# Order of the first transfers, a third slot for x, and an order of its own for head 0 in a two-layer decoder trunk

**Profiler page.** The page is one execution under the profiler, slowest core; times in us unless marked ns, Lnnn a source line. Parts: engine busy times, 40 slices in busy tenths (PEclk is TensorE's granted clock), DMA queues, the critical chain, the costliest instruction groups (busy, mean ns, idle before and its releaser), DMA issues.

```text
span 1312.9 us, 29215 instructions; the slowest of 8 cores (1301.3 to 1312.9 us)
## 1 busy us (share of the span) xinstructions
PE 1174.8 (89%) x9320; PEld 656.0 (50%) x9320; DVE 856.4 (65%) x1488; ACT 719.3 (55%) x1231; POOL 665.2 (51%) x520
## 2 busy tenths in 40 slices
PE   0279999999999999999689999999999999969995
PEld 0136656666666666665535546444444444434442
DVE  0137777777777877777637764476767676765775
ACT  1256767777777677777316554555555555531222
POOL 1025776777766677777737763122212122113877
PEclk9989999999999999999879999999999999998998
DMA  8914444443330122132445551131212103020453
GB/s 180 248 53 66 66 66 66 66 65 60 50 53 17 21 34 34 34 50 34 82 127 161 150 173 48 29 69 33 39 28 39 28 8 74 1 81 17 160 156 117
DMA packets 21604, 94.66 MB, mean 72 GB/s; under 512 B 3280, under 2 KB 3536, under 8 KB 17744
## 3 DMA queue, kind: packets, MB, share of 16 engines
q0 software_dynamic: 9792, 47.32, 22.0%
q1 hardware_dynamic: 11664, 45.48, 10.4%
HBM read 123.33 MB, written 16.78 MB: 107 GB/s over the span
## 4 chain that ended last, share of the span: by engine, by line
PE 55%; ACT 11%; DVE 10%; issue 10%; DMA 8%; POOL 5%; ACTq 0%; DVEq 0%; POOLq 0%; SPq 0%
PE pair L696 11%; PE pair L518 9%; PE pair L505 7%; ACT sb_arena L1044 7%; PE pair L544 7%; PE pair L529 7%; DVE sb_arena L1272 3%; DMA sb_oT<-ada_w 3%; DVE sb_arena L1280 3%; DMA sb_arena<-x 3%; ACT sb_arena L1023 2%; PE bank L557 2%; PE bank L599 1%; DMA sb_arena<-hg_w_out 1%; PE pair L781 1%
## 5 line engine op out<-in xcount | busy, mean ns | idle before, releaser
L696 PE MATMUL pair<-sb_arena,sb_oT 128*128 128x512 bf16 x1024 | 230.7, 387 | 3.7 <-DMA sb_arena<-hg_w_out 3.7
L356 POOL TENSOR_TENSOR sb_arena<-sb_arena,sb_den 128x512 f32<-128x512 f32 x64 | 66.6, 1040 | 307.0 <-DVE sb_den L1294 307.0
L696 PEld LDWEIGHTS pair<-sb_arena,sb_oT 128*128 128x128 bf16 x1024 | 101.8, 100 | 127.1 <-issue 13.9
L1272 DVE TENSOR_TENSOR sb_arena<-sb_arena 128x1024 bf16<-128x1024 bf16 x124 | 119.4, 963 | 44.5 <-ACT sb_arena L1044 44.5
L201 POOL TENSOR_TENSOR sb_arena<-sb_arena 128x512 f32<-128x512 f32 x64 | 68.0, 1062 | 148.0 <-DVE sb_arena L1119 143.2
L1044 ACT ACTIVATE sb_arena<-pair 128x1024 bf16<-128x1024 f32 x124 | 126.6, 1021 | 17.0 <-PE pair L781 16.2
L518 PE MATMUL pair<-sb_hT,sb_arena 128*128 128x512 bf16 x512 | 124.2, 386 | 7.8 <-ACT sb_arena L870 7.8
L505 PE MATMUL pair<-sb_hT,sb_arena 128*128 128x512 bf16 x512 | 123.9, 386 | 5.1 <-ACT sb_hT L860 3.7
L341 POOL TENSOR_TENSOR sb_arena<-sb_arena 128x1024 f32<-128x1024 f32 x32 | 82.9, 2592 | 89.3 <-ACT sb_arena L1011 89.3
L544 PE MATMUL pair<-sb_arena,sb_hT 128*128 128x128 bf16 x2048 | 124.2, 221 | 0.0
L764 PE MATMUL bank<-sb_arena,sb_hT 128*128 128x512 bf16 x512 | 123.2, 384 | 0.0
(11 more groups left out here) (113 smaller groups left out, 2119.5 us busy)
## 6 DMA issues: line engine op xcount, KB each, us to landing
out<-sb_arena SPq DMA_DIRECT2D x32, 512.0 KB, 3.4
sb_oT<-ada_w POOLq DMA_DIRECT2D x12, 1024.0 KB, 15.1
sb_arena<-sw_w_in POOLq DMA_DIRECT2D x9, 1024.0 KB, 9.4
sb_oT<-xT SPq DMA_DIRECT2D x4, 2048.0 KB, 17.9
sb_arena<-hg_w_fz POOLq DMA_DIRECT2D x16, 512.0 KB, 8.7
sb_arena<-hg_w_qv POOLq DMA_DIRECT2D x16, 512.0 KB, 6.6
sb_arena<-x SPq DMA_DIRECT2D x16, 512.0 KB, 7.7
sb_arena<-out SPq DMA_DIRECT2D x16, 512.0 KB, 5.0
```

The source lines that it names most:

```text
L696: mm = pe.matmul(banks[(tt % 2) * 2 + nb], oT[:, e, tt * 128:(tt + 1) * 128], w[:, nb * 512:(nb + 1) * 512], start=(e == 0), stop=(e == 15))
L1272: dve.tensor_tensor(p_, p_, Mk[o % 2][:, 1 - b, :, :].rearrange("p h t -> p (h t)"), ALU.mult).then_inc(pm1_ok, 1)
```

**Timings so far.**

| | us |
|---|---|
| time, median of 3 runs | 1318.11 (1315.37 to 1334.38) |
| the profiled execution's own time | 1313.97 |
| its span on the slowest core | 1312.9 |
| TensorE busy in the span | 1174.8 (89%) |
| VectorE / ScalarE / GpSimd busy | 856.4 / 719.3 / 665.2 |
| the spans of the 8 cores | 1301.3 to 1312.9 |

**Reference program.**

```python
c_act = silu(c)
mod = c_act @ ada_w[layer] + ada_b[layer]          # adaLN, ada_w: (1024, 3072) per layer
shift, scale, gate = split(mod, 3)
h = x * (1.0 + scale) + shift
# layer 0, per head of 128 columns:
q, fx, i, z = split(h @ w_in, 4)                   # w_in: (1024, 4 * 2048)
f = lb + (1 - lb) * sigmoid(fx); k = (1 - lb) * sigmoid(-fx)
S_t = diag(f_t) S_(t-1) + k_t i_t^T;  o_t = S_t^T q_t
o = rms_norm(o) * norm_w * silu(z)
y = o @ w_out
x = layer_norm(alpha * x + (1 + gate) * y, ln_g, ln_b)
```

**Patch.** GpSimd's queue issues the adaLN weights before the constants, with head 0's FZ weights after the second of the four; QV of head 0 is issued once block 1 of x has landed and FZ of head 1 once block 2 has. SyncE issues block 1 of x when the fourth adaLN tile has landed (before: the second), block 2 when block 1 has, and block 3 when `h0(0)` is done. Block 2 of x gets a slot of its own in the arena, at the place of `uu`, and each block a semaphore of its own; smask and ident_f are loaded later, with semaphores of their own. The periods -2 and -1 are replaced on each engine by a written-out order for head 0.

```diff
--- before.py
+++ after.py
@@ -123,6 +123,7 @@
         ada0 = [oTf[:, i * 4096:(i + 1) * 4096].rearrange("p (c n) -> p c n", n=512) for i in range(4)]
         ada1 = [oTf[:, (4 + i) * 4096:(5 + i) * 4096].rearrange("p (c n) -> p c n", n=512) for i in range(4)]
         xTs = [oTf[:, (4 + 2 * i) * 4096:(6 + 2 * i) * 4096].bitcast(F32).rearrange("p (c n) -> p c n", n=512) for i in range(2)]
+        xTs += [f32v(61, 4096).rearrange("p (c n) -> p c n", n=512), xTs[0]]
 
         wo0 = [bf16v(k, 2048).rearrange("p (c n) -> p c n", n=1024) for k in (16, 0, 4, 8, 28, 20, 24, 12)]
         wo1 = [bf16v(k, 4096).rearrange("p (c n) -> p c n", n=1024) for k in (53, 61, 69, 37)]
@@ -146,7 +147,8 @@
         ld_cst, ld_id, ld_tri, ld_gate, ld_dist = (
             sem("ld_cst"), sem("ld_id"), sem("ld_tri"), sem("ld_gate"), sem("ld_dist"))
         ld_ada0, ld_ada1 = [sem(f"ld_ada0{i}") for i in range(4)], [sem(f"ld_ada1{i}") for i in range(4)]
-        ld_xT = [sem(f"ld_xT{i}") for i in range(2)]
+        ld_xT = [sem(f"ld_xT{i}") for i in range(4)]
+        ld_sm, ld_idf = sem("ld_sm"), sem("ld_idf")
         ld_FZ, ld_QV = [sem("ld_FZa"), sem("ld_FZb")], [sem("ld_QVa"), sem("ld_QVb")]
         ld_wo0, ld_wo1 = [sem(f"ld_wo0{j}") for j in range(8)], [sem(f"ld_wo1{j}") for j in range(4)]
         ld_kv, ld_q1, ld_z1 = sem("ld_kv"), [sem("ld_q1a"), sem("ld_q1b")], [sem("ld_z1a"), sem("ld_z1b")]
@@ -388,12 +390,25 @@
                     pool_wo1(2)
 
         def pool_program():
+            pool_w_ada(ada0[0], ld_ada0[0], 0)
+            pool_w_ada(ada0[1], ld_ada0[1], 1)
+            pool_w_FZ(0)
+            pool_w_ada(ada0[2], ld_ada0[2], 2)
+            pool_w_ada(ada0[3], ld_ada0[3], 3)
             pool.dma_start(out=ident_b[:], in_=ident_d).then_inc(ld_id, 16)
             pool.dma_start(out=tri_b[:], in_=tri_d).then_inc(ld_tri, 16)
+            pool.wait_ge(ld_xT[1], 16)
+            pool_w_QV(0)
+            pool.wait_ge(ld_xT[2], 16)
+            pool_w_FZ(1)
             pool.dma_start(out=distm[:], in_=dist_d).then_inc(ld_dist, 16)
-            for j in range(4):
-                pool_w_ada(ada0[j], ld_ada0[j], j)
-            for h in range(-2, 17):
+            pool_gd(0)
+            pool_kt(0)
+            pool_kh(0)
+            pool_gd(1)
+            pool_kt(1)
+            pool_M(0)
+            for h in range(17):
                 pool_period(h)
 
             pool.wait_ge(n_ps, 64)
@@ -409,15 +424,18 @@
             sp.dma_start(out=lbl[:], in_=lbl_d).then_inc(ld_cst, 16)
             sp.dma_start(out=nw[:], in_=nw_d).then_inc(ld_cst, 16)
             sp.dma_start(out=esink[:], in_=sink_d.partition_broadcast(128)).then_inc(ld_cst, 16)
-            sp.dma_start(out=smask[:], in_=smask_d).then_inc(ld_cst, 16)
-            sp.dma_start(out=ident_f[:], in_=ident_d).then_inc(ld_cst, 16)
+
             sp.dma_start(out=xTs[0], in_=xT_d[0].rearrange("p (c n) -> p c n", n=512)).then_inc(ld_xT[0], 16)
-            sp.wait_ge(ld_ada0[1], 16)
+            sp.wait_ge(ld_ada0[3], 16)
             sp.dma_start(out=xTs[1], in_=xT_d[1].rearrange("p (c n) -> p c n", n=512)).then_inc(ld_xT[1], 16)
-            for b in range(2, 4):
-                sp.wait_ge(h0a_ok, 4 * (b - 1))
-                sp.wait_ge(h0d_ok, 4 * (b - 1))
-                sp.dma_start(out=xTs[b % 2], in_=xT_d[b].rearrange("p (c n) -> p c n", n=512)).then_inc(ld_xT[b % 2], 16)
+            sp.dma_start(out=smask[:], in_=smask_d).then_inc(ld_sm, 16)
+            sp.wait_ge(ld_xT[1], 16)
+            sp.dma_start(out=xTs[2], in_=xT_d[2].rearrange("p (c n) -> p c n", n=512)).then_inc(ld_xT[2], 16)
+            sp.wait_ge(h0a_ok, 4)
+            sp.wait_ge(h0d_ok, 4)
+            sp.dma_start(out=xTs[3], in_=xT_d[3].rearrange("p (c n) -> p c n", n=512)).then_inc(ld_xT[3], 16)
+            sp.wait_ge(ld_xT[3], 16)
+            sp.dma_start(out=ident_f[:], in_=ident_d).then_inc(ld_idf, 16)
             for L in range(2):
                 sp.dma_start(out=g1p[L][:], in_=adab_d[L:L + 1, 2 * D:3 * D].partition_broadcast(128)).then_inc(ld_gate, 16)
 
@@ -497,8 +515,6 @@
             if h == 0:
                 pe.wait_ge(h0a_ok, 4 * i + 4)
                 pe.wait_ge(h0d_ok, 4 * i + 4)
-                if i > 0:
-                    pe.wait_ge(th_ok, i)
             if prev_at > 0:
                 pe.wait_ge(prev, prev_at)
             for dc in range(8):
@@ -510,8 +526,6 @@
             if not 0 <= U < 64:
                 return
             h, i = U // 4, U % 4
-            if h == 0 and i > 0:
-                pe.wait_ge(sz_ok, i)
             if prev_at > 0:
                 pe.wait_ge(prev, prev_at)
             for dc in range(8):
@@ -678,6 +692,21 @@
                                        cactb[:, dc:dc + 1], start=(dc == 0), stop=(dc == 7))
             mm.then_inc(mod_ps, 1)
 
+        def pe_first():
+
+            pe.wait_ge(ld_FZ[0], 16)
+            pe_F(0, th_ok, 0)
+            pe_Z(0, th_ok, 0)
+            pe_F(1, th_ok, 0)
+            pe_Z(1, th_ok, 2)
+            pe_V(0, th_ok, 0)
+            pe_Q(0, sz_ok, 2)
+            pe_F(2, th_ok, 1)
+            pe_Z(2, sz_ok, 1)
+            pe_F(3, v_ok, 1)
+            pe_Z(3, qt_ok, 1)
+            pe_F(4, th_ok, 3)
+
         def pe_out(L, tt):
             i = L * 16 + tt
             for nb in range(2):
@@ -823,10 +852,12 @@
 
         def pe_program():
             pe.wait_ge(set_ok, 1)
+            pe_start()
+            pe_first()
             pe.wait_ge(ld_id, 16)
-            pe_start()
-            for h in range(-2, 17):
+            for h in range(17):
                 pe_period(h)
+            pe.wait_ge(ld_idf, 16)
             for tt in range(16):
                 pe_out(0, tt)
                 if tt >= 2 and tt < 15:
@@ -855,9 +886,9 @@
 
         def act_h0(b):
 
-            act.wait_ge(ld_xT[b % 2], 16 * (b // 2 + 1))
+            act.wait_ge(ld_xT[b], 16)
             for dc in range(0, 8, 2):
-                act.activation(hT[:, dc, b * 512:(b + 1) * 512], xTs[b % 2][:, dc, :], AF.Identity,
+                act.activation(hT[:, dc, b * 512:(b + 1) * 512], xTs[b][:, dc, :], AF.Identity,
                                bias=modfm[0][:, 0, dc:dc + 1], scale=modfm[0][:, 1, dc:dc + 1]).then_inc(h0a_ok, 1)
 
         def act_tF(U):
@@ -944,8 +975,6 @@
 
         def act_period(h):
             base = 4 * h
-            if h == -1:
-                act_h0(2)
             act_aa(base + 1)
             act_LnN(base - 2)
             act_tF(base + 5)
@@ -956,8 +985,6 @@
             act_E1(base + 2)
             act_kp(base + 5)
             act_tZ(base + 5)
-            if h == -1:
-                act_h0(3)
             act_aa(base + 2)
             act_E2(base + 3)
             act_sq(base + 1)
@@ -1061,7 +1088,7 @@
                     act_M(o + 1, (V % 16) // 2)
 
         def act_program():
-            act.wait_ge(ld_cst, 112)
+            act.wait_ge(ld_cst, 80)
             act.activation(cact[:], cT[:], AF.Silu).then_inc(cact_ok, 1)
             act.wait_ge(ldiff_ok, 1)
             act.activation(oml[:], lbm1[:], AF.Sigmoid, scale=-1.0).then_inc(oml_ok, 1)
@@ -1070,8 +1097,33 @@
             act.wait_ge(esink_ok, 1)
             act.wait_ge(mod_ok, 2)
             act_h0(0)
+            act_tF(0)
+            act_kp(0)
+            act_tZ(0)
             act_h0(1)
-            for h in range(-2, 17):
+            act_tF(1)
+            act_tZ(1)
+            act_g(0)
+            act_kp(1)
+            act_E2(0)
+            act_E1(0)
+            act_aa(0)
+            act_h0(2)
+            act_tF(2)
+            act_tZ(2)
+            act_kp(2)
+            act_h0(3)
+            act_tF(3)
+            act_tZ(3)
+            act_g(1)
+            act_kp(3)
+            act_E2(1)
+            act_g(2)
+            act_g(3)
+            act_E1(1)
+            act_tF(4)
+            act_tZ(4)
+            for h in range(17):
                 act_period(h)
             for tt in range(16):
                 if tt >= 2:
@@ -1088,9 +1140,9 @@
 
         def dve_h0(b):
 
-            dve.wait_ge(ld_xT[b % 2], 16 * (b // 2 + 1))
+            dve.wait_ge(ld_xT[b], 16)
             for dc in range(1, 8, 2):
-                dve.tensor_scalar(hT[:, dc, b * 512:(b + 1) * 512], xTs[b % 2][:, dc, :],
+                dve.tensor_scalar(hT[:, dc, b * 512:(b + 1) * 512], xTs[b][:, dc, :],
                                   modfm[0][:, 1, dc:dc + 1], modfm[0][:, 0, dc:dc + 1], ALU.mult, ALU.add).then_inc(h0d_ok, 1)
 
         def dve_V(U):
@@ -1194,8 +1246,6 @@
 
         def dve_period(h):
             base = 4 * h
-            if h == -1:
-                dve_h0(2)
             dve_N(base)
             dve_scan(base + 2)
             dve_u(base - 1)
@@ -1211,8 +1261,6 @@
             if 2 <= h <= 9:
                 dve_late_ada(h - 2)
             dve_sz(base + 5)
-            if h == -1:
-                dve_h0(3)
             dve_V(base + 2)
             dve_kT(base + 2)
```

(18 more changed lines are left out.)

**Predicted.** Transfers were taken to bound the kernel before head 0's recurrence. adaLN ending near 42 us, x block 3 landing near 72, and the first transpose near 82 instead of 89.84 gave 8 us off 1318: 1309 us, range 1300 to 1320.

**After the run.** The kernel needs nearly the same time, 0.28% more.

The change made the kernel slightly slower: 1318.43 us after against 1316.68 before (medians of 20 runs each). Runs in which the cores of a die were slowed are in these medians; the ratio without them is 1.0028, with a 95% interval of 1.0020 to 1.0035, or 0.0028 x 1317 = 3.7 us more. The span of the slowest core went from 1312.9 to 1316.8 us.

A forecast was written before the change was run, and what follows sets the result against it.

The forecast's parts named there:

- The transfers ahead of adaLN: Before head 0's recurrence: x block 1 out (6.6 us), FZ weights in (3.2), 1.5 more gained; adaLN ends near 42, not 47.
- The later transfers: After adaLN, before head 0's recurrence: x block 1 lands near 51 us, block 2 near 62, block 3 near 72.
- "Scaling it takes 3 us" and then the matmuls: After x block 3 lands: 3 us scaling, then F(3), Z(3), F(4) at 2 to 3.6 us each; first transpose near 82.
- The sentence that said the operands would be ready: At the first transpose: operands ready, since ScalarE, VectorE and GpSimd work on block 0 between the x blocks, not after.
- The wait ahead of the first transpose: On TensorE just before the recurrence's first transpose: the 4.31 us wait of the kernel before goes.
- what the period loop keeps: In the period loop: TensorE is busy 39.62 of 40 us from 90 to 130, so work arriving earlier keeps its gain.
- The way it could end slower: Before the recurrence: block latency, lower TensorE clock and ScalarE's queue start it near 95 us, kernel 1323; no separate chance.
- The late QV weights, the strongest rival: Before the recurrence; from the experiments, not the prediction: QV landing at 69.8 us and block 3 at 73.3 cause the loss.

**Why the prediction was wrong.**

It forecast 1309 us, some 8 us gained ahead of head 0's recurrence; the kernel became 3.7 us slower (ratio 1.0028, 1.0020 to 1.0035). The time lay inside the range of 1300 to 1320, the direction was wrong.

**The main cause.** In the written-out order for head 0, the scaling of x blocks 2 and 3 into hT stands behind other work in the queues of ScalarE and VectorE, and what stands behind in a queue did not start before what stands ahead of it. On the slowest core of the kernel after, block 2 landed by 64.3 us, but ScalarE scaled it at 71.9, behind the exponentials of unit 0, and VectorE at 76.0, behind the copy of V(0) and qt(0) (unit 0's query operand, made from Q), which wait for TensorE's V and Q and so for QV's transfer. TensorE's F(2) waited for that. Block 3 landed by 73.4 us and was scaled at 83.2, behind the evictions of F(2) and Z(2), so that the first delay was handed on. With the transfers and TensorE's order left as the change has them, and only these scalings moved forward in the two queues (and one wait added ahead of F(4)), the kernel took 1307.04 us, 0.9951 of before (0.9939 to 0.9963), and the first transpose of the recurrence started at 83.3 us, against 93.5 in the change and 88.9 before. The Trainium skill, PSUM — Partial Sum Buffer, in the section Engine vs sequencer instructions, says that the queues of ScalarE, VectorE and GpSimd are strict FIFO. The trace agrees: VectorE's scaling starts 0.66 us after qt(0) does, 11.7 us after its data had landed.

**The transfers ahead of adaLN: right.** The prediction took x block 1 out of them, put FZ in, and had adaLN end near 42 and F(0) start near 47. They came at 42.2 and 46.9 us on the slowest core.

**The later transfers: right within 3 us.** It put x block 1 at 51, block 2 at 62 and block 3 at 72 us; they landed by 51.9, 64.3 and 73.4. For the QV weights, which landed at 69.8, the sum had no time at all.

**"Scaling it takes 3 us" and then the matmuls: the step that failed.** The prediction added up block 3's landing at 72 us, 3 us of scaling, and F(3), Z(3) and F(4), to a first transpose near 82. The scaling does take 2.9 us, but the sum let it start when block 3 lands. It started 9.8 us later. That is nearly the whole miss: the first transpose of the slowest core came at 93.4 us where 82 was summed, 11.4 later, of which the later landing of block 3 is another 1.4; from the scaling on, the 10.1 us up to the transpose are the 3 us and the three matmul groups of the sum. The sentence that said the operands would be ready, since the engines work on block 0 between the x blocks, saw only the gain of that interleaving: work on block 0 done between the x blocks is work that the x blocks wait behind. The diff showed it: the call that scales block 2 on VectorE comes after the copy of V(0) and qt(0), which need V, Q, and the weights that are requested only after block 1. With the scaling first, the transpose came at 83.3 in the median, near the 82 that was summed, but partly by luck: there TensorE ran without a pause from the landing of QV at 69.6 us, through V, Q, F(2) and Z(2), and F(3) did not wait for block 3, on which the sum was built.

**The wait ahead of the first transpose, and what the period loop keeps: right.** The prediction let the 4.31 us wait of the kernel before go, and it went. It held that work which reaches the period loop sooner keeps what it gained; with the scalings moved forward the first transpose came 5.6 us sooner than before in the median, and the kernel took 6.4 us less.

**The way it could end slower: half right.** It named 95 us for the start of the recurrence and 1323 us, through the latency of single blocks, a lower clock between them, and ScalarE's queue; the measured median was 93.5 us, and 1318.4 us. The landings were near the forecast, so latency was not it. The queues were the cause, and not ScalarE's alone: in the change F(2) is released last by VectorE's half of block 2, and moving that one call brought the median transpose from 93.5 to 89.8 us and the ratio to 1.0013 (1.0005 to 1.0022). The lower clock came as well: in the 10 us from 60 to 70 us TensorE was granted 0.50, its lower level of 1.2 GHz, after waits of 3.8 us before F(1) and 0.8 us before Z(1), and F(1) took 3.57 us where F(2) at the full clock took 1.89. What that cost in the end was not measured.

**The late QV weights, the strongest rival: not the main cause.** TensorE waits 4.7 us for them in the change, and VectorE's queue hands their lateness on to block 2. With QV issued early the wait is gone and the first transpose comes 2.9 us sooner in the median (90.6), but the latest core is where it was (95.5 against 95.3 us) and the ratio is 1.0023 (1.0014 to 1.0033), overlapping the change's; TensorE then waits 6.35 us for VectorE's half of block 2. With the scaling first, the loss is gone though QV is as late as before, and QV early gains nothing on top (0.9966, 0.9953 to 0.9980, against 0.9951, 0.9939 to 0.9963): on the slowest core TensorE has V and Q behind it sooner, and then waits 5.65 us for VectorE's half of block 2, which even there stands behind the first scan.

**Order against transfers.** With the old order and the new transfers the kernel is level with before (1.0005, 0.9995 to 1.0014). With the new order and the old transfers it is 8.4 us slower (1.0064, 1.0048 to 1.0081). So the order cost 8 us and the new transfers, under it, gave back some 5; under the old order they gave nothing: F(0) came some 5 us sooner, but block 3 was scaled at 72.4 us instead of 70.6, and the old periods do unit 0's chain of ScalarE, VectorE and GpSimd work after that. From the scaling of block 3 to the first transpose it was 17.6 us on the slowest core (18.9 before).

**What stays open.** How much of the 10 us between the change and the kernel with the scaling first is the lower clock and how much the waits themselves was not separated. No run has VectorE's half of block 2 ahead of the first scan together with an early QV, so what QV early could give then is open. The order with the scaling first was not run with the old transfers, so the share of the new ones in its 6.4 us is open.

**What to carry to other kernels.**

When a program order is written out by hand for engines with in-order queues, each operation that feeds the bottleneck has to be set against its own data's arrival: look, on every engine, at what stands in front of it and at what that waits for. A sum of transfer times plus durations holds only if the consumer stands first in its queue when the data land; in a trace it shows as the distance from landing to start. An edit that makes transfers earlier and one that reorders engines should be timed apart, since one can hide the other: here the new transfers were worth nothing with the old order, and hid 5 of the 8 us that the new order cost.

**What the runs showed of the hardware that was not expected.**

QV of head 0, 0.5 MB and cast on the way, took 17.3 us from issue at 52.4 us to landing, while x blocks 2 and 3 were in flight on the other queue; x block 2, four times the size in the destination, took 11.8 us in the same stretch, and block 1, issued with no weights beside it, 9.7. Two things show on the slowest core. From 52 to 57 us the software queue moved no packet at all, though QV was issued at 52.4; why the first one comes so late is open. And from there on its packets are small, about 4 KB against 16 KB. The queues from 58 to 62 us:

```profile
q1 hardware_dynamic: 47, 0.77, 63.5%
q0 software_dynamic: 48, 0.20, 36.7%
```

The Trainium skill, DMA: Bandwidth & Descriptors, section Queues, rings and completion order, says that each engine takes turns between its queues, packet by packet. These rows agree with it: 48 packets against 47, but a quarter of the bytes. The 91 against 165 packets of the whole stretch from 52 to 64 us are unequal because of its first 5 us.

The start differs between the cores, and the difference is kept to the end of the stage: in the kernel after the eight cores' first transposes lie between 90.3 and 95.3 us, and their output projections between 658.9 and 664.7 us, in nearly the same order of cores. In the two cores with the first transpose at 90.3 us QV had landed by 64.8 us, in the slowest one at 69.8.
